# Masked copies out of PSUM over the query columns alone, in the recurrence of the second block

### What does this kernel compute?

```python
def step(s, inp):
    qc, kc, vc, gc = inp
    b = jnp.cumsum(gc, axis=2)
    o_inter = jnp.einsum("bhtd,bhdv->bhtv", qc * jnp.exp(b), s)
    diff = b[:, :, :, None, :] - b[:, :, None, :, :]
    decay = jnp.exp(jnp.where(causal[:, :, None], diff, -jnp.inf))
    scores = jnp.einsum("bhtd,bhsd,bhtsd->bhts", qc, kc, decay)
    o_intra = jnp.einsum("bhts,bhsv->bhtv", scores, vc)
    ...
s_f, o_f = gla_chunk_scan(q, k_f, v, g_f, s0_fwd)
s_b, o_b = gla_chunk_scan(flip(q), flip(k_b), flip(v), flip(g_b), s0_bwd)
```

### What does the change do?

The predicated copies of `put` go over half the columns. In each block of 2m query columns the mask has ones in one half alone: the upper half for direction 0, the lower half for direction 1. `of_q` picks that half out of the destination, the mask and the PSUM bank, so an instruction has 128x256 elements where it had 128x512. The first step (a multiplication that writes all columns) and the plain copies of level 128 stay as they were; so do the number of instructions and all waits.

```diff
+            def of_q(ap, d, m):
+
+                return ap.rearrange("p h (n two t) -> p h n two t", two=2, t=m)[:, :, :, 1 - d, :]
+
             def put(v, i):
 
                 d, m = steps[i]
@@
-                name = C(f"lvT{m}" if d == 0 else f"lv{m}")
+                name = over(C(f"lvT{m}" if d == 0 else f"lv{m}"), 4)
                 for T in range(2):
                     dst = AT[:, :, T, 128 * T:128 * T + 128]
                     if i == 0:
-                        tt(dst, c[T], over(name, 4), ALU.mult).then_inc(*dve_done.next())
+                        tt(dst, c[T], name, ALU.mult).then_inc(*dve_done.next())
                     else:
-                        nc.vector.copy_predicated(dst, over(name, 4).bitcast(I32), c[T])\
+
+                        nc.vector.copy_predicated(of_q(dst, d, m), of_q(name, d, m).bitcast(I32), of_q(c[T], d, m))\
                             .then_inc(*dve_done.next())
```

### Where does the old version spend its time?

How to read it: one execution, slowest core, us unless ns; L and a number is a source line. 1 busy time by engine, 2 the same in 40 slices (tenths; PEclk the granted TensorE clock), 3 DMA queues, 4 the chain that set the end, 5 groups by cost and what they waited for, 6 DMA issues and landing times. The chain is left out here.

```text
span 2628.8 us, 37674 instructions
## 1 busy us (share of the span) xinstructions
PE 2432.5 (93%) x15604; PEld 1525.7 (58%) x15605; DVE 557.1 (21%) x1176; ACT 429.8 (16%) x821; POOL 35.1 (1%) x28
## 2 busy tenths in 40 slices
PE   7998899999999898999999999999997987678887
PEld 5787678888787774444444444444445555554444
DVE  2224320001234223000100100000023236521222
ACT  2223110001223113001100110000011143220001
POOL 0001000000001000000000000000000000000000
PEclk9999999999999899999999999999999998889999
DMA  8335444443335464999899899989991124329996
GB/s 332 136 137 204 168 176 144 145 159 128 128 129 209 156 230 187 386 389 396 321 387 392 330 384 388 389 318 393 389 371 65 48 80 167 130 103 395 386 386 280
DMA packets 92009, 659.78 MB, mean 251 GB/s; under 512 B 10112, under 2 KB 11520, under 8 KB 12288
## 3 DMA queue, kind: packets, MB, share of 16 engines
q1 hardware_dynamic: 89568, 649.11, 63.4%
q10 hardware_dynamic: 2336, 9.09, 0.9%
HBM read 657.11 MB, written 1.05 MB: 250 GB/s over the span
## 5 line engine op out<-in xcount | busy, mean ns | idle before, releaser
L434 PE MATMUL bank<-ring,arena 128*64 128x512 f32 (+2 forms) x5712 | 1059.7, 528 | 32.9 <-DMA ring<-stream_dram 26.7
L434 PEld LDWEIGHTS bank<-ring,arena 128*64 128x64 f32 (+1 forms) x5712 | 427.0, 137 | 646.7 <-issue 593.6
L434 PE MATMUL bank<-hT,ring 128*128 128x256 f32 (+1 forms) x2432 | 588.6, 403 | 19.6 <-ACT hT L717 10.7
L434 PEld LDWEIGHTS bank<-hT,ring 128*128 128x128 f32 x2432 | 468.4, 194 | 127.6 <-issue 66.3
L434 PE MATMUL bank<-arena 64*64 64x64 f32 (+5 forms) x4848 | 321.6, 255 | 46.2 <-DVE arena L3468 17.2
L434 PEld LDWEIGHTS bank<-arena 64*64 64x64 f32 (+4 forms) x4848 | 292.3, 157 | 107.5 <-issue 42.0
L434 PE MATMUL bank<-arena,ring 128*128 128x256 f32 (+3 forms) x944 | 208.0, 382 | 1.7 <-issue 1.7
L434 PEld LDWEIGHTS bank<-arena,ring 128*128 128x128 f32 (+3 forms) x944 | 172.7, 185 | 34.5 <-issue 4.6
L2415 DVE TENSOR_TENSOR arena<-arena,bank 128x512 f32<-128x512 f32 x28 | 19.3, 688 | 763.1 <-PE bank L434 763.1
L434 PE MATMUL bank<-ring,hT 128*32 128x512 f32 x576 | 80.0, 658 | 20.5 <-ACT hT L610 13.1
L434 PE MATMUL bank<-arena,const 128*128 128x256 f32 (+4 forms) x240 | 66.5, 428 | 34.3 <-ACT arena L670 10.8
(11 more groups left out here) (369 smaller groups left out, 1114.5 us busy)
## 6 DMA issues: line engine op xcount, KB each, us to landing
ring<-stream_dram SPq DMA_DIRECT2D x618, 1024.0 KB, 7.3
arena<-late_dram ACTq DMA_DIRECT2D x1, 2432.0 KB, 8.5
const<-const_dram ACTq DMA_DIRECT2D x1, 1664.0 KB, 11.8
xT<-x_dram ACTq DMA_DIRECT2D x1, 1024.0 KB, 14.9
hT<-ctx_dram ACTq DMA_DIRECT2D x1, 1024.0 KB, 5.8
late<-late_dram ACTq DMA_DIRECT2D x1, 1024.0 KB, 7.6
out<-arena SPq DMA_DIRECT2D x4, 256.0 KB, 2.1
vec<-vec_dram ACTq DMA_DIRECT2D x1, 748.0 KB, 15.7
```

Of the source, the lines that this page charges most:

```text
L434: return nc.tensor.matmul(out, lhsT, rhs, start=start, stop=stop)
```

### What were the times without the change?

| what | value |
|---|---|
| time, median of 3 runs | 2639.85 us (2636.89 to 2641.61) |
| time of the profiled execution | 2630.67 us |
| its span | 2628.8 us |
| TensorE busy over the span | 2432.5 us, 93% |
| VectorE busy over the span | 557.1 us, 21% |
| VectorE busy in 2231 to 2245 us of the span | 14.00 of 14 us, TensorE 12.70, granted clock 0.99 |
| VectorE busy in 2245 to 2259 us | 13.70 of 14 us, TensorE 10.32, granted clock 0.88 |
| VectorE busy in 2259 to 2275 us | 6.27 of 16 us, TensorE 10.39, granted clock 0.70 |

### What was predicted before the run?

The prediction took VectorE to set the recurrence's pace, with TensorE's floor almost at the shortened round. 5.9 us from eleven pairs plus 0.5 us of clock gave 6.4 us less, 2633.5 us, range 2629.5 to 2637 us.

### What happened to the run time?

The edit hardly moved the run time (-0.36%).

| | before | changed |
|---|---|---|
| time, median of 13 runs each | 2638.81 us (2629.47 to 2644.38) | 2627.22 us (2623.47 to 2637.2) |
| ratio, changed to before | | 0.9964, 95% interval 0.9952 to 0.9976 |
| profiled execution, its span | 2630.67 us, 2628.8 us | 2627.29 us, 2625.4 us |
| VectorE busy over the span | 557.1 us | 550.3 us |

The kernel became faster by 0.36%, which is 9.5 us with an interval of 6.3 to 12.7 us. The two medians lie 11.6 us apart; the 2.1 us beyond the ratio are scatter.

The account below looks back on a forecast made before the run.

Parts of the forecast that it names:

- VectorE sets the rounds of the recurrence: Recurrence: VectorE has next to no idle time, so its saving shortens each round while TensorE keeps up; 0.53 us a pair.
- short runs at the full rate: Halved copies: column runs down to one element at level 1 cost 1.04 ns an element; a copy falls from 720 to 455 ns.
- The price from the larger levels: Element price from two sizes of tensor operation, 1.04 ns; 256 elements less save 0.27 us a copy, 0.53 us a pair.
- the sum over the recurrence: Eleven of 13 pairs, ahead of the matmuls at 2254.77 us, save 0.53 us each, 5.9 us; the last two give nothing.
- some of the slow clock's 1.3 us comes back for good: Last matmuls of the recurrence, 3.35 us against 2.05 us elsewhere: shorter TensorE waits return part of 1.3 us, counted as 0.5.
- What follows the recurrence is shifted as a whole: Behind the recurrence: everything only moves earlier, since weight chunks lie ready in the ring; no gain or loss counted there.

Follow-up runs that it names:

- second comparison: The changed kernel, unedited, timed once more beside the kernel before on the same chip: ratio 0.9977 (0.9963 to 0.9990), 6.1 us.

### Why was the prediction right or wrong?

The forecast was 2633.5 us, 6.4 us less, with a range of 2629.5 to 2637 us. The measured median is 2627.22 us and the ratio 0.9964 (0.9952 to 0.9976). The direction was right, the time lies below the range. The forecast started from a median of 2639.85 us, which 13 runs put at 2638.81 us: 1.0 us of the miss of 6.3 us is this start. The traces from the recurrence on add up to a gain of 7.4 and 8.0 us, 1.0 to 1.6 us more than forecast, and inside this sum larger errors of both signs cancel. The other 4 us or so no stretch of the traces shows; the medians lie 11.6 us apart where the ratio gives 9.5 us, and a second comparison, of 12 and 23 runs, gave a gain of 6.1 us. So single terms of the forecast miss by more than their sum does, and that the time fell out of the range is in part scatter.

**Main cause, and right: VectorE sets the rounds of the recurrence, and ten of the thirteen pairs of copies became 0.57 us shorter.** From level 4 on a pair took 0.76 us instead of 1.33 us, and the recurrence took 63.3 us instead of 68.2 us in two traces each. These 4.9 us are the largest term of the gain. With the halving from level 4 on alone the recurrence took 63.6 us and the kernel 0.9975 of the time before (0.9963 to 0.9987). With those halved copies made twice over it took 70.2 us: the 0.79 us that came back to each of ten pairs made it 6.9 us longer. The kernel as a whole took 1.0002 of the time before (0.9988 to 1.0016).

**Wrong: short runs at the full rate.** The forecast took one price of 1.04 ns an element at every level, since the multiplications step through the same halves without loss. The pairs at levels 1 and 2, three of thirteen, still took 1.30 to 1.32 us. Measured by itself, a predicated copy of 256 elements a partition out of PSUM into every second element of SBUF took 722 ns, against 441 ns into a contiguous destination; a strided source in PSUM (441 ns) or a strided mask (440 ns) cost nothing. The Trainium skill, page "SBUF — State Buffer", section "Door 1: The DMA port swizzle (why `[64,N]` ≈ `[32,N]`)", says that four-byte elements can be strided for free as long as two accesses or more fall into one 16-byte line. By that rule the stride of two would be free; the plain copies agree (294 ns contiguous and 293 ns strided as a source in SBUF), the predicated copy into such a destination doesn't (722 against 441 ns), and the measurement decides. The price from the larger levels was a little low: 0.57 us saved a pair against 0.53 forecast.

**Partly wrong: the sum over the recurrence.** Eleven pairs at 0.53 us were to give 5.9 us, and 0.5 us of clock on top. The recurrence gave 4.9 us. Eight of those eleven pairs saved anything worth counting, 4.6 us; in the first round of the backward direction VectorE waited 0.99 us for TensorE, whose 16 matmuls took 2.97 us there, where the kernel before took 2.05 us and VectorE had no such wait; and at the end the matmuls that had taken 3.35 us took 2.05 us. 4.6 - 1.0 + 1.3 is 4.9 us.

**Wrong: that some of the slow clock's 1.3 us comes back for good.** The forecast counted 0.5 us. All 1.3 us came back inside the recurrence, but the next product took 3.79 us where it had taken 3.05 us, and from the last plain copy to the projection's end the changed kernel took 63.2 us against 61.9 us. The lower clock had moved from one product to the next. The Trainium skill, page "TensorE: Matmul & The Clock Gate", section "What's actually happening", puts it thus: "the default state is throttled, and activity releases the throttle". The trace agrees in kind: that product follows 4.19 us in which TensorE waited, and its granted clock was 0.50, the lower level of 1.2 GHz. In the kernel before the wait was 4.19 us too and the clock of the product 0.64, a mix of both levels.

**The step that failed most: "What follows the recurrence is shifted as a whole".** The forecast put at nothing what could change behind the recurrence. It was +1.3 us up to the projection's end and -3.6 to -4.0 us behind that. Only the 222 us from the experts' first add on are alike in all traces to 0.8 us. The stretch before them (norm, routing and first experts) took 80.6 and 80.8 us in the two traces of the changed kernel and 84.4 and 84.5 us in the two of before, with a granted clock of 0.87 against 0.75 over 25 us of it (a mix of the levels 2.4 and 1.2 GHz). The same 291 matmul records were busy 57.1 us there instead of 60.9 us. Two lines of the timeline show it. Before:

```profile
2358.13 11.97 PE L434 MATMUL bank<-ring,arena 128*64 128x512 f32 x48 [2.53 <-issue]
```

and changed:

```profile
2356.21 10.52 PE L434 MATMUL bank<-ring,arena 128*64 128x512 f32 x48 [2.53 <-issue]
```

The same 48 matmuls, far from the change, took 1.45 us less. These 3.6 to 4.0 us were in no term of the sum; without them the traces would add up to a gain of 3.8 and 4.1 us, with them to 7.4 and 8.0 us. Only with them is the sum inside the interval of the measured 9.5 us (6.3 to 12.7 us). The second comparison gave a ratio of 0.9977 (0.9963 to 0.9990), 6.1 us, and its interval holds either sum. That its 6.1 us is close to the forecast's 6.4 us is luck, since the recurrence gave 1.5 us less than forecast, the stretch behind it cost 1.3 us and the routing stretch gave back more than both.

What goes with the length of that stretch in every trace is the place at which the clock falls inside it. In the five traces with a long stretch the granted clock fell to 0.50 at 7.7 to 7.9 us behind the start of the projection's last adds and was back at 1.00 at 14.6 to 14.7 us. In the six with a short one it fell at 8.0 to 8.1 us and was back at 11.4 to 11.5 us (in one of them 9.3 and 12.7 us). So a tenth of a microsecond parts stretches of 84.4 us from stretches of 81.0 us. The halved copies are not enough for the short one: with eleven further copies a little behind the recurrence the changed kernel had the early fall and the long stretch (84.4 us). A shorter recurrence is not needed for it: with the halved copies made twice over, in a recurrence 2 us longer than before, came the late fall and the short stretch (80.5 us). No trace with full-width copies had the late fall. The time of arrival alone is not it either: three vector additions behind the recurrence, which shifted what follows by 3.5 to 3.6 us, left the stretch long with full-width copies (84.8 us) and short with halved ones (80.5 us). Why the change moves the fall by a tenth of a microsecond, and whether the place of the fall is the cause, stays open: no run moved it alone. Nor does the mean clock of whole runs prove that the untraced runs had the short stretch: it was 0.9685 against 0.9670, and 0.9677 against 0.9664, where single runs of one kernel scatter by 0.002, and the kernel before with one addition more had 0.9680 without the short stretch.

**The range was too narrow.** It held the uncertainty of the recurrence, but not that a change can move the clock of stretches behind it, which here was worth +1.3 and -3.6 us. Nor did it hold how far the starting time itself moves: the median of the kernel before was 2638.81, 2634.18 and 2635.32 us in three comparisons, the last two on different chips.

### What carries over to other kernels?

Halve a masked copy to the columns that the mask can hit when VectorE sets the round, but look at the destination's runs: at four elements and more in a run a pair of copies of half the elements took 57% of the time, at one or two elements next to nothing was saved. When a change on VectorE shifts the waits of TensorE, add a few us to either side of the sum for stretches behind it, and look at their granted clock, and at where it falls against the work, before calling a difference a gain of the change. Compare stretches between marks that the change can't move, since the same code ahead of the mark took between 2192 and 2204 us here.

### What did the runs show of the hardware?

- A predicated copy of 128x256 elements took 722 ns into every second element and 441 ns into a contiguous destination; a plain copy took 425 ns into the strided one and 404 ns into the contiguous one. In the kernel pairs with runs of one and of two elements took 1.30 to 1.32 us, pairs with runs of four and more 0.76 us.
- Stretches ahead of the routing mostly repeat closely from trace to trace, even those with changes of clock in them: the recurrence 68.19, 68.23 and 68.20 us with full-width copies (one addition behind it in the last), 63.32 to 63.40 us in five traces with halved ones. One trace with full-width copies, with three additions behind it, had 67.61 us.
- In the kernel before, an instruction of 1.23 us put on the chain of waits behind the recurrence cost 0.1 us up to the projection's end, as the modulation product behind it took 2.21 instead of 3.58 us; three of them (3.7 us) cost 3.6 us to the same mark, counted from the recurrence's start. In the changed kernel one cost 2.2 us and three cost 3.5 us.
- The granted clock fell inside the routing stretch at 7.72 to 7.92 us behind the projection's last adds in five traces, with 84.4 to 84.9 us for the stretch, and at 8.02 to 9.28 us in six, with 80.5 to 81.8 us. TensorE was busy 60.94 us in it in the kernel before and 57.14 us in the changed one, with 291 matmul records each.
